# Choosing 16 of 33 key blocks with two rounds of maximum-of-eight and replacement instead of a 33 by 33 comparison

## The chip, the core and the metric

The kernel runs on one core of one Trainium2 chip. The metric is device time in microseconds (us) of one execution. Engines are called PE (the matrix engine; PEld is its weight load), DVE (vector), ACT (scalar), POOL (GpSimd) and SP (the engine that only issues transfers).

## What is computed

The reference is one inference step of a two-layer decoder trunk: a prompt of 512 tokens and a group of 8 sample sequences with 4 new tokens each, which share the weights. Layer 0 mixes a gated convolution with retention, layer 1 is sparse attention with three branches, and each is followed by a feed-forward network with a convolution. The change sits in the sparse attention of the sample group. There each query sees 2048 past keys. They are first scored in compressed form (127 overlapping blocks), those probabilities are summed into 33 selection blocks of 64 keys, and the 16 blocks of the highest score are attended to:

```
def select_blocks(p, q_pos, n_slc):
    overlap = jnp.asarray(cmp_to_slc(p.shape[-1], n_slc))
    imp = jnp.einsum("bgjtn,nm->bgtm", p, overlap)
    blk = jnp.arange(n_slc)[None, :]
    cur = (q_pos // SLC_BLOCK)[:, None]
    causal = blk <= cur
    forced = (blk == 0) | (blk == cur) | (blk == cur - 1)
    score = jnp.where(causal, imp + jnp.where(forced, FORCE_BONUS, 0.0), NEG_INF)
    _, idx = lax.top_k(score, min(SLC_TOPN, n_slc))
```

The kernel doesn't gather the chosen blocks. It scores all 2048 keys, adds -1e30 to those of blocks that are not chosen, and takes the softmax over all.

## The kernel before

All products run in two or three passes of fp32 parts (a high and a low part of each operand). Weights stream through a ring of four pieces. The program is one instruction stream per engine, written out by hand, and the streams meet at semaphores. The order of work around the change is therefore fixed by the text of five functions: `NSA_SP`, `NSA_PE`, `NSA_ACT`, `NSA_DVE`, `NSA_POOL`. Each has an inner function `pair(r)` (SP: `key_pages`), which handles two of the eight sample sequences, so there are pairs 0 to 3 (r is 0 to 3), from about 1055 us to 1366 us of the span.

What one pair does, in PE's order:

- **Compression.** `compress(v, b)` (lines 768 to 772) multiplies eight chunks of cached rows by the compression weights, six products of 512 columns for each chunk, 48 in all. It is called for keys of both sequences ("ck0", "ck1"), then values ("cv0", "cv1"). ACT makes the high part of a chunk (`high`, L985) and DVE the low part (`low`, L1171), from pages that lie in `slots`.
- **Compressed scores** (L795), whose softmax ends in `pc`; then the sum over heads ("J", L800), which DVE copies into `pj` (L1221).
- **Selection on DVE**, lines 1222 to 1234, one instruction after another, each waiting for the one before: the score (L1222 to L1224), the rank of each block by comparing all 33 with all 33 (L1228 to L1233), and the mask `rank_a` (L1234). Lines 1235, 1236, 1171 and 1240 follow, four small jobs that stand ahead of the mask's use in DVE's stream.
- **Scores of all keys** on PE beside it: L822 (32 products, needs the selected-key pages, "slc_k"), L826 and L827 (new keys; the last of L827 increments "ss1"), L832 (window keys, "ws"). DVE adds the mask to the scores while it moves them out of PSUM ("sv", L1245, needs ss1 and the mask), then L1249 and the maximum (L1250).
- **`compress(1, 1)`** ("cv1") waits on PE for sv, because it writes the same banks of PSUM.
- **The tail**: transposes of the probabilities (L839 to L853), the compressed values (L809), and the weighted sums of values `weigh` (L866). These need the pages of selected values, "slc_v".

SP issues a page (128 KB) at a time, in this order for a pair: slc_k after ck0 and ck1; 24 pages of cmp_k of the next pair after ss0 and ss1; then it waits for cv1 and issues 8 pages of slc_v and the last 8 of cmp_k. POOL issues cmp_v at the pair's start, 16 pages of slc_v after cv0 and 8 more after cv1, and the window rows. In lines:

```
after("ss1")
load_pages(sp, "cmp_k", 1, pages)
...
after("cv1")
load_pages(sp, "slc_v", 3, pages[0:4], landed=half_in)
```

DVE ran pairs 0 to 2 as a loop (`with ve.Fori(0, 3)`, L1281) and pair 3 written out.

Of the kernel before, what the change touches and what calls it, by code (L numbers as in the profile page):

```python
# [16 lines left out]
ALU = mybir.AluOpType  # L17
ACT = mybir.ActivationFunctionType
AX = mybir.AxisListType
# [17 lines left out]
NSLC = 33  # L37
TOPN = 16
W = 512
NEG = -1e30  # L40
ALPHA = 4.0 ** 0.25
EPS = 1e-5
CW = 2 + SEQ + NB * (2 + NT)
# [61 lines left out]
def layout_consts():  # L105

    c = {}
    c["ident"] = np.eye(128)
    c["mean_d"] = np.full((128, 128), 1.0 / D)
    c["mean_h"] = np.full((128, 128), 1.0 / 128)  # L110
    pos = np.concatenate([np.arange(SEQ), np.tile(PAST + np.arange(NT), NB)]).astype(np.float32)
    inv = (np.float32(10000.0) ** (-np.arange(64, dtype=np.float32) / np.float32(64))).astype(np.float32)
    ang = (pos[None, :] * inv[:, None]).astype(np.float32).astype(np.float64)
    c["rope_cos"] = np.concatenate([np.cos(ang)] * 2)
    c["rope_sin"] = np.concatenate([-np.sin(ang), np.sin(ang)])
    swap = np.zeros((128, 128))
    swap[(np.arange(128) + 64) % 128, np.arange(128)] = 1.0
    c["swap"] = swap
    lg = np.log1p(-np.exp2(-5.0 - np.arange(RH)))
    scale = 128 ** -0.5  # L120
    m, n = np.arange(128)[:, None], np.arange(128)[None, :]
    c["decay"] = np.concatenate([np.where(n >= m, np.exp(g * np.maximum(n - m, 0)), 0) * scale for g in lg], 1)
    c["qdec"] = np.concatenate([np.tile(np.exp((np.arange(128) + 1.0) * g) * scale, (128, 1)) for g in lg], 1)
    c["kdec"] = np.stack([np.exp((127.0 - np.arange(128)) * g) for g in lg], 1)
    t = np.arange(NS)
    same = (t[:, None] // NT) == (t[None, :] // NT)
    dt = t[None, :] - t[:, None]
    ds_ = np.concatenate([np.where(same & (dt >= 0), np.exp(g * np.maximum(dt, 0)), 0) * scale for g in lg], 1)
    c["decay_s"] = np.pad(ds_, ((0, 96), (0, 0)))
    c["qdec_s"] = np.concatenate([np.tile(np.exp((t % NT + 1.0) * g) * scale, (128, 1)) for g in lg], 1)  # L130
    c["kdec_s"] = np.pad(np.stack([np.exp((NT - 1.0 - t % NT) * g) for g in lg], 1), ((0, 96), (0, 0)))
    c["seq_of"] = np.pad((t[:, None] // NT == np.arange(NB)[None, :]).astype(float), ((0, 96), (0, 0)))

    row = np.arange(128)
    rb, rgp, rg2, rj, rt = row // 64, row // 32 % 2, row // 16 % 2, row // 4 % 4, row % 4
    c["causal"] = np.where(n <= m, 0.0, NEG)
    blk = np.arange(32)[None, :] * 16 + 31
    tok = (np.arange(4)[None, :] * 128 + np.arange(128)[:, None])[:, :, None]
    ok = (blk[None] <= tok) & (np.arange(32) < NCP - 1)[None, None]
    c["cmp_mask"] = np.where(ok, 0.0, NEG).reshape(128, 128)  # L140
    c["cmp_valid"] = ok.astype(float).reshape(128, 128)
    sel = np.zeros((128, 3, 128))
    for br in range(3):
        sel[br * 16 + rgp * 8 + rj * 2 + rg2, br, row] = 1.0
    c["head_of_row"] = sel.reshape(128, 384)
    pair, b2, tt = t // 8, t // 4 % 2, t % 4
    c["token_of_row"] = ((b2[None, :] == rb[:, None]) & (tt[None, :] == rt[:, None])).astype(float)
    key = (rb * 4 + rgp * 2 + rg2) * 4 + rt
    c["heads_sum"] = (key[:, None] == key[None, :]).astype(float)
    j = np.arange(NSLC)  # L150
    c["bonus"] = np.tile(np.where((j == 0) | (j >= NSLC - 2), 1e4, 0.0), (128, 1))
    c["earlier"] = np.tile((j[None, :] < j[:, None]).astype(float).reshape(1, -1), (128, 1))
    fm = np.zeros((128, 4, NS))
    for r in range(4):
        own = (pair[None, :] == r) & (b2[None, :] == rb[:, None]) & (tt[None, :] <= rt[:, None])
        fm[:, r] = np.where(own, 0.0, NEG)
    c["fresh_mask"] = fm.reshape(128, 128)
    c["win_mask"] = np.where(np.arange(32)[None, :] > rt[:, None], 0.0, NEG)
    return {k: np.ascontiguousarray(v, dtype=np.float32) for k, v in c.items()}
# [2 lines left out]
CONSTS = layout_consts()  # L162

KEEP = ["ident", "mean_d", "causal", "cmp_mask", "cmp_valid", "head_of_row", "token_of_row", "heads_sum",
        "bonus", "earlier", "fresh_mask", "win_mask"]
EARLY = ["mean_h", "rope_cos", "rope_sin", "swap", "decay", "qdec", "kdec", "decay_s", "qdec_s", "kdec_s", "seq_of"]

VECS = [("sconv", 16), ("gn_g", 4), ("ln_g", 32), ("ln_b", 32), ("fconv", 2 * FC * 4), ("pe", 32)]
# [2 lines left out]
def build(nc, A):  # L171
    ctx = ExitStack()
    with ctx:
        def sem(name):
            return ctx.enter_context(nc.semaphore(name))
# [33 lines left out]
        def alloc(n, base=None):  # L209
            b = top if base is None else base  # L210
            b[0] += n
            return span(F, b[0] - n, n)
# [28 lines left out]
        K = {}  # L241
        at = 0
        for k in KEEP:
            n = CONSTS[k].shape[1]
# [20 lines left out]
        for k in EARLY:  # L265
            n = CONSTS[k].shape[1]
# [180 lines left out]
        sc_s = alloc(2048 + NS, e)  # L447
# [3 lines left out]
        qb = alloc(256, e).rearrange("p (b g n) -> p b g n", b=2, g=2)  # L451
        pc = alloc(128, e)
        pj = alloc(136, e)
        score, rank_a, rank_b = alloc(NSLC), alloc(NSLC), alloc(NSLC)
        pt_all = alloc(23 * 128, e).rearrange("p (t n) -> p t n", t=23)
        cmpx = sc_s[:, 0:NSLC * NSLC].rearrange("p (m n) -> p m n", m=NSLC)
        assert e[0] <= RING_AT + 7 * 1024, e[0] - RING_AT
        pt_s = [pt_all[:, t, :] for t in range(16)]
        pt_w = [pt_all[:, 16 + t, :] for t in range(4)]
# [25 lines left out]
        class Units:  # L485
# [3 lines left out]
            def done(self, eng, name, R, u):  # L489
# [10 lines left out]
        XP = Steps(sem("smp_pe"), ["ck0", "ck1", "k20", "k21", "sc", "cv0", "J", "v20", "ss0", "ss1", "ws", "cv1",  # L500
                                   "tc", "ts0", "ts1", "tw", "ts2", "ts3", "v21", "pv1", "po"])
        XD = Steps(sem("smp_dve"), ["pre0", "pre1", "kc0", "kc1", "cmx", "crc", "cp", "pre2", "pj", "im", "sc1", "sc2",
                                    "eq", "tri", "r1", "gt", "r2", "rk", "mk", "cf", "pg", "vc0", "sv", "sf", "smx",
                                    "wv", "wf", "wmx", "src", "sfa", "sP", "wrc", "wfa", "wP", "pre3", "ts0", "ts1", "vc1",
                                    "pv", "ov"])
        XA = Steps(sem("smp_act"), ["B0", "h0", "B1", "h1", "ce", "B2", "h2", "se", "we", "B3", "h3", "tc", "tw", "ts2", "ts3"])
# [533 lines left out]
        def NSA_DVE(ve, take, lo):  # L1040
# [144 lines left out]
            def pair(r, last):  # L1185
# [9 lines left out]
                def step(name, op):  # L1195

                    op.then_inc(XD.sem, 1)
                    ve.wait_ge(XD.sem, XD.at(name, r))
# [24 lines left out]
                step("sc1", ve.tensor_tensor(score, score, pj[:, 4:136].rearrange("p (m n) -> p m n", n=4)[:, :, 0], ALU.add))  # L1223
                step("sc2", ve.tensor_tensor(score, score, K["bonus"], ALU.add))  # L1224

                other = score.unsqueeze(1).to_broadcast([128, NSLC, NSLC])
                own = score.unsqueeze(2).to_broadcast([128, NSLC, NSLC])
                step("eq", ve.tensor_tensor(cmpx, other, own, ALU.is_equal))  # L1228
                step("tri", ve.tensor_tensor(cmpx, cmpx, K["earlier"].rearrange("p (m n) -> p m n", m=NSLC), ALU.mult))
                step("r1", ve.tensor_reduce(rank_a, cmpx, AX.X, ALU.add))  # L1230
                step("gt", ve.tensor_tensor(cmpx, other, own, ALU.is_gt))
                step("r2", ve.tensor_reduce(rank_b, cmpx, AX.X, ALU.add))
                step("rk", ve.tensor_tensor(rank_a, rank_a, rank_b, ALU.add))  # L1233
                step("mk", ve.tensor_scalar(rank_a, rank_a, TOPN - 0.5, NEG, ALU.is_gt, ALU.mult))  # L1234
                step("cf", ve.tensor_copy(s_fac[:, 0:1].unsqueeze(1), growv[:, 0:1, bass.ds(r, 1)]))
                ve.tensor_scalar(pc[:, 0:NCMP], pc[:, 0:NCMP], s_fac[:, 0:1], None, ALU.mult).then_inc(XD.sem, 1)

# [40 lines left out]
                        op = ve.tensor_copy(dst.rearrange("p j (b t) -> p b j t", b=2), src[64 * h:64 * h + 64, :, g, h, :, :])  # L1278
                op.then_inc(XD.sem, 1)

            with ve.Fori(0, 3) as r:  # L1281
                pair(r, False)
            pair(3, True)
            lo(PB["out1"], 0, None)
            for u in range(2):
                ve.wait_ge(att_hi, u + 1)
# [663 lines left out]
        def _(ve):  # L1950
# [170 lines left out]
            def norm(r, name):  # L2121
# [4 lines left out]
                def first_rows(m):  # L2126

                    ve.wait_ge(pieces, PB[name] + (m + 1) * pp)
                    whole = x_rows if r == 2 else as_f32(xhs)
                    ve.scalar_tensor_tensor(out=half(y[:, m, :]), in0=half(whole[:, m, :]), scalar=float(ALPHA), in1=pset(m),  # L2130
                                            op0=ALU.mult, op1=ALU.add).then_inc(freed[m], 1)
                    ve.wait_ge(freed[m], SB[name] + 1)
                    if r == 2:
                        ve.sem_inc(ln_first, 1)
                        return
                    ve.scalar_tensor_tensor(out=y[:, m, :], in0=as_f32(xls[:, m, :]), scalar=float(ALPHA), in1=y[:, m, :],
                                            op0=ALU.mult, op1=ALU.add).then_inc(ln_first, 1)

                def shifted(m):

                    if r == 2:
                        ve.scalar_tensor_tensor(out=y[:, m, :], in0=x_rows[:, m, :], scalar=float(ALPHA), in1=shift,
                                                op0=ALU.mult, op1=ALU.subtract).then_inc(ln_w, 1)
                        ve.wait_ge(ln_w, 12 * r + 2 * (m - 2) + 1)
                        ve.sem_inc(ln_w, 1)
                        return
                    ve.scalar_tensor_tensor(out=y[:, m, :], in0=as_f32(xls[:, m, :]), scalar=float(ALPHA), in1=shift,
                                            op0=ALU.mult, op1=ALU.subtract).then_inc(ln_w, 1)
                    ve.wait_ge(ln_w, 12 * r + 2 * (m - 2) + 1)
                    ve.scalar_tensor_tensor(out=y[:, m, :], in0=as_f32(xhs[:, m, :]), scalar=float(ALPHA), in1=y[:, m, :],  # L2150
                                            op0=ALU.mult, op1=ALU.add).then_inc(ln_w, 1)
# [403 lines left out]
```

## Time and profile before

| what | us |
|---|---|
| median of 3 runs | 1846.49 |
| lowest and highest of them | 1843.77, 1852.25 |
| the profiled execution's own time | 1849.84 |
| its span | 1848.3 |
| PE busy | 1735.4 (94% of the span) |
| DVE busy | 1022.1 (55%) |
| ACT busy | 694.2 (38%) |
| POOL busy | 402.0 (22%) |

The busy share of PE says that matmuls lie nearly everywhere; it does not say how many of them waited or ran at the lower of its two clocks. That is read from single stages. Times inside the program are counted from the span's start.

### The profile page before, as it was taken

The page shows a single profiled execution, that of the slowest core. Times are in us where ns is not written, and L with a number is a line of the kernel's source. Part 1 is how long each engine was busy: PE and PEld are TensorE (multiplying, and loading weights), DVE is VectorE, ACT ScalarE, POOL GpSimd, SP SyncE. Part 2 cuts the span into 40 slices and gives each one's busy share as a digit, 9 for nine tenths or more (in the row PEclk, how much of TensorE's full clock was granted, in tenths as well). Part 3 has the DMA queues.
Part 4 walks back from the last instruction along what each step waited for, and adds up shares of the span by engine and source line. Part 5 has one row for each costly group of instructions (what it writes and reads, how often), then busy time and mean ns, then how long its engine had stood idle before and what let it go on. Part 6 is the DMA issues. An engine that isn't in the chain of part 4 may idle for free.

```text
span 1848.3 us, 35693 instructions
## 1 busy us (share of the span) xinstructions
PE 1735.4 (94%) x13422; PEld 1579.3 (85%) x13422; DVE 1022.1 (55%) x1536; ACT 694.2 (38%) x1271; POOL 402.0 (22%) x644
## 2 busy tenths in 40 slices
PE   8999988999999998999888889898889999999997
PEld 8999888999999998998555557575579999999997
DVE  3356478545454536224888665646647655444445
ACT  3222224333333223232677645544443433333223
POOL 0006236000000214001000164445606200000114
PEclk9999799999999999998999999998989999999999
DMA  6221131322223223314000088888832222223232
GB/s 263 91 69 58 35 109 48 107 89 91 83 88 90 84 82 107 99 65 155 16 1 1 19 290 263 292 275 254 289 105 80 74 90 91 82 88 93 83 91 73
DMA packets 90930, 206.26 MB, mean 112 GB/s; under 512 B 13353, under 2 KB 52810, under 8 KB 90066
## 3 DMA queue, kind: packets, MB, share of 16 engines
q1 hardware_dynamic: 73026, 145.00, 24.6%
q0 software_dynamic: 16800, 54.76, 8.9%
q10 hardware_dynamic: 1008, 5.16, 0.7%
q8 instruction: 68, 1.11, 0.3%
q14 instruction: 28, 0.23, 0.0%
HBM read 188.10 MB, written 16.76 MB: 111 GB/s over the span
## 4 chain that ended last, share of the span: by engine, by line
PE 81%; DVE 11%; ACT 2%; issue 2%; SPq 2%; DMA 1%; DVEq 0%; ACTq 0%
PE ps L1424 55%; PE ps L1439 6%; PE ps L768 3%; PE ps L769 3%; PE ps L697 2%; PE ps L711 2%; PE ps L771 2%; SPq L532 1%; PE ps L772 1%; DVE rest L1132 1%; DVE slots L2179 1%; DVE piece_parts L1954 1%; PE ps L866 1%; PE ps L687 1%; DVE x_parts L2187 1%
## 5 line engine op out<-in xcount | busy, mean ns | idle before, releaser
L1424 PE MATMUL ps<-x_parts,piece_parts 128*128 128x272 f32 x5952 | 759.2, 290 | 7.8 <-DVE x_parts L1968 7.7
L1424 PEld LDWEIGHTS ps<-x_parts,piece_parts 128*128 128x128 f32 x5952 | 754.0, 190 | 11.0 <-DVE piece_parts L1954 7.7
L1954 DVE TENSOR_TENSOR piece_parts<-ring,piece_parts 128x1024 fp32r<-128x1024 f32 (+1 forms) x200 | 255.9, 1285 | 243.3 <-ACT piece_parts L1722 239.1
L1722 ACT ACTIVATE piece_parts<-ring 128x1024 fp32r<-128x1024 f32 (+1 forms) x200 | 205.7, 1031 | 154.0 <-DMA ring<-in_w_down 99.6
L1424 PE MATMUL ps<-big_parts,piece_parts 128*128 128x272 f32 x1568 | 250.9, 292 | 6.4 <-DVE big_parts L1287 6.4
L1424 PEld LDWEIGHTS ps<-big_parts,piece_parts 128*128 128x128 f32 x1568 | 219.1, 192 | 8.4 <-issue 8.1
L985 ACT ACTIVATE chunk_hi<-slots 128x512 fp32r<-128x512 f32 x128 | 78.8, 627 | 136.9 <-PE ps L771 136.9
L768 PE MATMUL ps<-chunk_hi,x_parts 128*128 128x512 f32 x256 | 106.6, 417 | 20.7 <-DVE ring L1249 11.9
L1171 DVE TENSOR_TENSOR slots_low<-slots,chunk_hi 128x512 fp32r<-128x512 f32 x128 | 86.3, 690 | 70.9 <-ACT chunk_hi L985 70.5
L1424 PE MATMUL ps<-hidden_parts,piece_parts 128*128 128x272 f32 x592 | 122.0, 288 | 0.0
L2429 POOL COPY slots<-slots 128x2 f32 (+1 forms) x44 | 9.6, 218 | 447.1 <-ACT slots L1913 446.9
L769 PE MATMUL ps<-chunk_hi,big_parts 128*128 128x512 f32 x256 | 103.8, 406 | 0.0
L1439 PE MATMUL ps<-x_parts,piece_parts 128*128 128x272 f32 x576 | 83.2, 303 | 13.7 <-DVE piece_parts L1954 7.9
L1439 PE MATMUL ps<-big_parts,piece_parts 128*128 128x272 f32 x608 | 93.0, 290 | 1.6 <-DVE piece_parts L1954 1.6
L1439 PEld LDWEIGHTS ps<-x_parts,piece_parts 128*128 128x128 f32 x576 | 78.1, 199 | 18.2 <-DVE piece_parts L1954 9.2
L1424 PEld LDWEIGHTS ps<-hidden_parts,piece_parts 128*128 128x128 f32 x592 | 93.0, 189 | 0.0
L2283 DVE TENSOR_SCALAR slots<-slots,rest 128x560 f32<-128x560 f32 x44 | 25.2, 572 | 114.1 <-ACT slots L1913 76.9
L1439 PEld LDWEIGHTS ps<-big_parts,piece_parts 128*128 128x128 f32 x608 | 84.0, 188 | 2.3 <-DVE piece_parts L1954 2.0
L768 PEld LDWEIGHTS ps<-chunk_hi,x_parts 128*128 128x128 f32 x256 | 50.5, 197 | 40.4 <-issue 19.0
L1921 ACT ACTIVATE slots<-slots 128x512 f32<-128x512 f32 x44 | 27.8, 632 | 134.0 <-DVE slots L2286 134.0
L697 PEld LDWEIGHTS ps<-rest,slots 128*128 128x128 f32 x320 | 35.8, 146 | 49.4 <-DVE slots L1147 46.7
L2286 DVE SCALAR_TENSOR_TENSOR slots<-slots,rest 128x560 f32<-128x560 f32 x88 | 70.6, 802 | 12.6 <-DVE slots L2286 4.8
(322 smaller groups left out, 2312.2 us busy)
## 6 DMA issues: line engine op xcount, KB each, us to landing
ring<-in_w_up SPq DMA_DIRECT2D x88, 512.0 KB, 3.4
ring<-in_w_in SPq DMA_DIRECT2D x48, 512.0 KB, 3.5
ring<-in_w_down SPq DMA_DIRECT2D x32, 512.0 KB, 3.5
slots<-in_cmp_k SPq DMA_DIRECT2D x128, 128.0 KB, 2.8
slots<-in_cmp_v POOLq DMA_DIRECT2D x128, 128.0 KB, 2.6
slots<-in_slc_k SPq DMA_DIRECT2D x128, 128.0 KB, 6.0
slots<-in_slc_v POOLq DMA_DIRECT2D x96, 128.0 KB, 2.6
ring<-in_w_out SPq DMA_DIRECT2D x16, 512.0 KB, 3.5
```

Of the source, the lines that this page charges most:

```text
L697: mm = pe.transpose(ps[:, 5 + g2, kt * 128:(kt + 1) * 128], prob[:, br, 512 * g2 + kt * 128:512 * g2 + (kt + 1) * 128], K["ident"])
L711: mm = pe.matmul(out[g2], v_nat_p[:, br, kt, vc[g2]], pt[:, 4 * g2 + kt, :], start=br == 0 and kt == 0, stop=False)
L768: pe.matmul(dst[part], w1_h[:, v, wc[part]], high, start=c == 0, stop=False)
L769: pe.matmul(dst[part], w1_l[:, v, wc[part]], high, start=False, stop=False)
L771: pe.matmul(dst[0], w1_h[:, v, wc[0]], low, start=False, stop=c == 7).then_inc(chunk_free, 1)
L985: act.activation(chunk_hi[c % 4], rows[:, c, :, :], ACT.Copy).then_inc(chunk_high, 1)
L1171: ve.tensor_tensor(low_rows[:, c, :, :], rows[:, c, :, :], as_f32(chunk_hi[c % 4]), ALU.subtract).then_inc(chunk_low, 1)
L1424: mm = pe.matmul(ps[:, 2 * psum_set + h, 0:HT], split[slot][w_part][:, k * 128:(k + 1) * 128], rhs(k)[v_part][:, TOK[h]], start=start and ...
L1439: mm = pe.matmul(ps[:, bank, 0:HT], split[slot][w_part][:, k * 128:(k + 1) * 128], rhs(k)[v_part][:, TOK[h]], start=start and n == 0 and w ...
L1722: act.activation(split[s][0][:, 0:size], raw[s][:, 0:size], ACT.Copy).then_inc(w_hi, 1)
L1954: ve.tensor_tensor(split[s][1][:, 0:size], raw[s][:, 0:size], as_f32(split[s][0][:, 0:size]), ALU.subtract).then_inc(w_lo, 1)
L2286: ve.scalar_tensor_tensor(out=c, in0=a[:, q:q + CO], scalar=w[:, q:q + 1], in1=c, op0=ALU.mult, op1=ALU.add).then_inc(fd.sem, 1)
```

## The change

The comparison goes, and with it the constant `earlier` (1089 columns in each of 128 partitions) that broke ties. In its place `max` takes the eight largest of the 33 scores, `match_replace` overwrites them with -1e30, and both are done once more. A score that is still above -5e29 is then not chosen and gets -1e30 in the mask. DVE's loop over pairs 0 to 2 is written out as well.

```
-    c["earlier"] = np.tile((j[None, :] < j[:, None]).astype(float).reshape(1, -1), (128, 1))
...
-        score, rank_a, rank_b = alloc(NSLC), alloc(NSLC), alloc(NSLC)
+        score, rank_a, best = alloc(NSLC), alloc(NSLC), alloc(8)
...
-                other = score.unsqueeze(1).to_broadcast([128, NSLC, NSLC])
-                own = score.unsqueeze(2).to_broadcast([128, NSLC, NSLC])
-                step("eq", ve.tensor_tensor(cmpx, other, own, ALU.is_equal))
-                step("tri", ve.tensor_tensor(cmpx, cmpx, K["earlier"].rearrange("p (m n) -> p m n", m=NSLC), ALU.mult))
-                step("r1", ve.tensor_reduce(rank_a, cmpx, AX.X, ALU.add))
-                step("gt", ve.tensor_tensor(cmpx, other, own, ALU.is_gt))
-                step("r2", ve.tensor_reduce(rank_b, cmpx, AX.X, ALU.add))
-                step("rk", ve.tensor_tensor(rank_a, rank_a, rank_b, ALU.add))
-                step("mk", ve.tensor_scalar(rank_a, rank_a, TOPN - 0.5, NEG, ALU.is_gt, ALU.mult))
+                step("top0", ve.max(out=best, in_=score))
+                step("out0", ve.match_replace(out=score, in_to_replace=best, in_values=score, imm_value=TAKEN))
+                step("top1", ve.max(out=best, in_=score))
+                step("out1", ve.match_replace(out=score, in_to_replace=best, in_values=score, imm_value=TAKEN))
+                step("mk", ve.tensor_scalar(rank_a, score, TAKEN / 2, NEG, ALU.is_gt, ALU.mult))
...
-            with ve.Fori(0, 3) as r:
-                pair(r, False)
-            pair(3, True)
+            for r in range(4):
+                pair(r, r == 3)
```

DVE's stream in pair 3, from the score to the mask, before:

```order
L1224 TENSOR_TENSOR rest<-rest 128x33
L1228 TENSOR_TENSOR ring<-rest 128x1089
L1229 TENSOR_TENSOR ring<-ring,rest 128x1089
L1230 TENSOR_REDUCE rest<-ring 128x33
L1231 TENSOR_TENSOR ring<-rest 128x1089
L1232 TENSOR_REDUCE rest<-ring 128x33
L1233 TENSOR_TENSOR rest<-rest 128x33
L1234 TENSOR_SCALAR rest<-rest 128x33
L1235 COPY rest<-rest 128x1
```

and the same stretch now, with the lines of the changed file (six fewer):

```order
L1223 TENSOR_TENSOR rest<-rest 128x33
L1225 MAX rest<-rest 128x8
L1226 MATCH_REPLACE rest<-rest 128x33
L1227 MAX rest<-rest 128x8
L1228 MATCH_REPLACE rest<-rest 128x33
L1229 TENSOR_SCALAR rest<-rest 128x33
L1230 COPY rest<-rest 128x1
```

Six instructions became four; all else in the stretch stands as it did. `rest` holds the small tiles, `ring` the 33 by 33 comparison.

DVE's stream at the start of pair 0, in the loop before:

```order
L1281 UNCONDITIONAL_BRANCH
L1281 ISA
L1171 TENSOR_TENSOR slots_low<-slots,chunk_hi_60 128x16x32
L1170 REGISTER_ALU
L1171 TENSOR_TENSOR slots_low<-slots,chunk_hi_61 128x16x32
L1170 REGISTER_ALU
```

and now:

```order
L1170 TENSOR_TENSOR slots_low<-slots,chunk_hi_60 128x16x32
L1170 TENSOR_TENSOR slots_low<-slots,chunk_hi_61 128x16x32
L1170 TENSOR_TENSOR slots_low<-slots,chunk_hi_62 128x16x32
```

The loop's branch and the register arithmetic ahead of each wait are gone, and the body stands three times more, so that DVE's stream has 1022 rows where it had 973. The streams of PE, ACT, POOL and SP keep their order; one transfer, `rest<-in_keep`, shrinks from 2466 to 1377 columns.

## Rows read from the trace of the kernel before

**Rows 1.** The page: busy time of the engines, and the share of DMA by slices.

```profile
PE 1735.4 (94%) x13422; PEld 1579.3 (85%) x13422; DVE 1022.1 (55%) x1536; ACT 694.2 (38%) x1271; POOL 402.0 (22%) x644
...
DMA  6221131322223223314000088888832222223232
```

**Rows 2.** The chain that ended last, pair 0: start us, us, what.

```profile
1095.90 1.31 DVE ring L1228
...
1102.77 0.19 DVE rest L1234
...
1104.51 2.21 DVE ring L1245
...
1107.99 0.43 PE ps L768
...
1111.27 0.23 PE ps L768
...
1119.65 0.25 PE ps L772
```

**Rows 3.** Waits, 1050 to 1366 us: us in total, times, longest.

```profile
PEld ps L768 <- issue: 19.0, 10, 6.9
...
PE ps L768 <- DVE ring L1249: 11.9, 3, 6.0
...
PE ps L768 <- DVE ring L1245: 5.8, 1, 5.8
```

**Rows 4.** DVE's timeline, pair 3: start us, us, instruction.

```profile
1324.50 0.29 DVE L1222 TENSOR_REDUCE rest<-ring 128x33 f32<-128x132 f32 x1
...
1325.31 1.29 DVE L1228 TENSOR_TENSOR ring<-rest 128x1089 f32<-128x1089 f32 x1
...
1331.94 0.20 DVE L1233 TENSOR_TENSOR rest<-rest 128x33 f32<-128x33 f32 x1
1332.17 0.18 DVE L1234 TENSOR_SCALAR rest<-rest 128x33 f32<-128x33 f32 x1
1332.39 0.15 DVE L1235 COPY rest<-rest 128x1 f32<-128x1 f32 x1
...
1333.71 2.28 DVE L1245 TENSOR_TENSOR ring<-ps,rest 128x2048 f32<-128x2048 f32 x1
```

**Rows 5.** PE's timeline, pair 3; in brackets the idle time before.

```profile
1324.30 1.92 PE L822 MATMUL ps<-slots,ring 128*32 128x512 f32 x16 [1.54 <-DMA slots<-in_slc_k]
...
1329.06 0.21 PE L827 MATMUL ps<-big,ring 128*32 128x32 f32 x2
1329.08 1.05 PE L832 MATMUL ps<-big,ring 128*32 128x512 f32 x7
1336.13 0.79 PE L768 MATMUL ps<-chunk_hi,x_parts 128*128 128x512 f32 x1 [6.00 <-DVE ring L1249]
```

**Rows 6.** PE's timeline, pairs 1 and 2.

```profile
1182.01 0.79 PE L768 MATMUL ps<-chunk_hi,x_parts 128*128 128x512 f32 x1 [3.35 <-DVE ring L1249]
...
1248.64 2.46 PE L822 MATMUL ps<-slots,ring 128*32 128x512 f32 x16 [2.02 <-DMA slots<-in_slc_k]
...
1260.19 0.79 PE L768 MATMUL ps<-chunk_hi,x_parts 128*128 128x512 f32 x1 [2.50 <-DVE ring L1249]
```

**Rows 7.** SP's timeline: issue of pages, pairs 0 to 3.

```profile
1100.32 17.65 SPq L532 DMA_DIRECT2D slots<-in_cmp_k  x24
1120.12 3.95 SPq L532 DMA_DIRECT2D slots<-in_slc_v  x8
...
1177.99 18.53 SPq L532 DMA_DIRECT2D slots<-in_cmp_k  x24
1197.40 3.95 SPq L532 DMA_DIRECT2D slots<-in_slc_v  x8
...
1257.04 16.72 SPq L532 DMA_DIRECT2D slots<-in_cmp_k  x24
1274.63 3.95 SPq L532 DMA_DIRECT2D slots<-in_slc_v  x8
...
1350.50 4.33 SPq L532 DMA_DIRECT2D slots<-in_slc_v  x8
```

**Rows 8.** PE's timeline, tails of pairs 0, 1 and 3.

```profile
1129.72 1.95 PE L866 MATMUL ps<-slots,ring 128*32 128x128 f32 x64 [0.87 <-DMA slots<-in_slc_v]
...
1204.27 5.37 PE L866 MATMUL ps<-slots,ring 128*32 128x128 f32 x128 [2.15 <-DMA slots<-in_slc_v]
...
1358.57 5.61 PE L866 MATMUL ps<-slots,ring 128*32 128x128 f32 x128
```

**Rows 9.** Windows: the stretch, busy us of each engine, granted clock, DMA share, GB/s.

```profile
1335.00:1340.00 5.00, 3.87 (x9) 3.11 (x10) 4.09 (x4) 0.63 (x1) 2.92 (x5) 0.52 0.94 327
```

More of the change, by code:

```diff
@@ L40 @@
 NEG = -1e30
+TAKEN = -1e30
 ALPHA = 4.0 ** 0.25
@@ L164 @@
 KEEP = ["ident", "mean_d", "causal", "cmp_mask", "cmp_valid", "head_of_row", "token_of_row", "heads_sum",
-        "bonus", "earlier", "fresh_mask", "win_mask"]
+        "bonus", "fresh_mask", "win_mask"]
 EARLY = ["mean_h", "rope_cos", "rope_sin", "swap", "decay", "qdec", "kdec", "decay_s", "qdec_s", "kdec_s", "seq_of"]
@@ L453, in build @@
         pj = alloc(136, e)
-        score, rank_a, rank_b = alloc(NSLC), alloc(NSLC), alloc(NSLC)
+        score, rank_a, best = alloc(NSLC), alloc(NSLC), alloc(8)
         pt_all = alloc(23 * 128, e).rearrange("p (t n) -> p t n", t=23)
-        cmpx = sc_s[:, 0:NSLC * NSLC].rearrange("p (m n) -> p m n", m=NSLC)
         assert e[0] <= RING_AT + 7 * 1024, e[0] - RING_AT
@@ L502, in build @@
         XD = Steps(sem("smp_dve"), ["pre0", "pre1", "kc0", "kc1", "cmx", "crc", "cp", "pre2", "pj", "im", "sc1", "sc2",
-                                    "eq", "tri", "r1", "gt", "r2", "rk", "mk", "cf", "pg", "vc0", "sv", "sf", "smx",
+                                    "top0", "out0", "top1", "out1", "mk", "cf", "pg", "vc0", "sv", "sf", "smx",
                                     "wv", "wf", "wmx", "src", "sfa", "sP", "wrc", "wfa", "wP", "pre3", "ts0", "ts1", "vc1",
```

## The prediction

> **What bounds the kernel now.** I read the page first. PE is busy for 94% of the span, DVE for 55% [rows 1]. So DVE sets the pace only where PE waits for it, and a shorter DVE instruction is worth nothing elsewhere. In the slices of the sample stage the transfers are at eight tenths, four times the level around them [rows 1]: whatever comes earlier there may meet a transfer that doesn't.
>
> Next, the chain that ended last, in pair 0. It runs through DVE from the comparison (1095.90) to the mask (1102.77), on to the masked scores (L1245, 1104.51 to 1106.72), and then into PE's `compress(1, 1)`, which ends at 1119.90 [rows 2]. Then the waits: PE stood before L768 for L1249 (the instruction whose start marks the end of L1245) 11.9 us in three pairs and for L1245 5.8 us in the fourth, 17.7 us in all [rows 3]. By pair this is 5.8, 3.35, 2.50 and 6.00 us [rows 3, 5, 6]. These waits are all that the change can shorten at first hand.
>
> Last, who else feeds that point. L1245 needs the mask and also ss1, the last product of L827. In pair 3 ss1 was there at 1329.06 + 0.21 = 1329.27 [rows 5], and L1245 began at 1333.71 [rows 4]. So 4.4 us of the delay is DVE's own, and no more can be won there.
>
> **What DVE saves.** From L1228 to L1234 it takes 1332.17 - 1325.31 = 6.86 us: five instructions of 1.29 us, one of 0.20 and six gaps of about 0.03 [rows 4]. In their place stand four instructions on 33 or 8 columns. No row shows `max` or `match_replace`. Their nearest rows are the 33-column instructions (0.18 and 0.20 us) and the reduction over 132 columns (0.29); the lower bound is a one-column copy (0.15), the upper one an instruction over 1089 columns (1.29) [rows 4]. I take 0.25 each, a little above the 33-column rows, since a maximum has eight values to give out: 4 x (0.25 + 0.03) = 1.1 us, between 0.7 and 5.3. DVE's section shrinks by 5.8 us a pair (1.6 to 6.2), 23 us over four. That sum is not the gain.
>
> One rule speaks against the edit. The Trainium skill, "VectorE: DVE Perf Modes", section "The TRN2 errata", says that each instruction that reads SBUF pays a fixed extra latency whatever its size, and advises tiles of 512 elements or more. The rows agree as to the latency (33 columns cost 0.20 us, 33 times as many 1.29 [rows 4]), and four short instructions are still cheaper than five long ones.
>
> **What of it reaches PE.** From L1234 to L1245 DVE needs 1333.71 - 1332.17 = 1.54 us for its small jobs [rows 4]. In pair 3 the mask's path would be ready at 1325.31 + 1.1 + 1.54 = 1327.95, and L1245 then waits for ss1, until 1329.3. PE starts 2.42 us after L1245 (1336.13 - 1333.71 [rows 4, 5]), so at 1331.7 instead of 1336.1. L832 ends at 1329.08 + 1.05 = 1330.13 [rows 5], so PE still waits 1.5 us. That remainder has nothing to do with DVE's section and I take it for every pair: the waits 5.8, 3.35, 2.50 and 6.0 lose 4.3, 1.85, 1.0 and 4.5 us, 11.7 together. Since ss1 ends last, the price of the new instructions is covered: they may cost 1.35 us more in pair 3 before they show.
>
> **The clock after the wait.** After the wait PE's products came every 0.43 us (L768 at 1107.99) and later every 0.23 (L768 at 1111.27) [rows 2]; in pair 3 the granted clock over that stretch was 0.52, the lower level of 1.2 GHz for nearly all of it [rows 9]. So the 48 products took 1119.90 - 1106.77 = 13.1 us in pair 0 where 48 x 0.233 = 11.2 would do. Idle times of 2.0 us and more were followed by slow products (2.46 us for sixteen L822 in pair 2 [rows 6]), one of 1.54 us was not (1.92 us [rows 5]). With 1.5 us left I take the clock to hold in most pairs, and the compression to need 11.4 us. That gives 1.7 us a pair in pairs 0 to 2 and 2.7 in pair 3, where it took longest, from 1336.1 to 1350.3 (SP starts after it [rows 7]); nothing if the clock falls anyway. At the end of cv1 the lead is then 6.0, 3.5, 2.6 and 7.2 us, 19.3 in all.
>
> **What the transfers take back.** After cv1 SP issues the value pages that the tail needs. But in pairs 0 to 2 SP is busy until then with 24 pages of cmp_k, released by ss0 and ss1, and those don't move. It ends at 1117.97, 1196.52 and 1273.76, and with some 0.87 us for reading page numbers the values start at 1118.8, 1197.4 and 1274.6, against 1120.12, 1197.40 and 1274.63 before [rows 7]. So the issue comes earlier by 1.3, 0 and 0 us. A little more comes from POOL: its 8 pages of slc_v do start with cv1, go into an earlier stretch, and leave SP's less company, which I put at up to 1 us of earlier landing. PE already waited for these pages (0.87 and 2.15 us in pairs 0 and 1 [rows 8]), and will wait longer; in pair 1 its last 128 products took 5.37 us, in slow clock, while 64 took 1.95 in pair 0 [rows 8]. I take the gains at the end of the pair as 2.0, 1.3 and 1.0 us for pairs 0 to 2 (each between 0 and the lead above). In pair 3 there is no cmp_k of a next pair: SP waits for cv1 alone, PE found the values there (no wait before L866 at 1358.57 [rows 8]), and all 7.2 us stay.
>
> **Smaller edits.** The loop written out saves a branch and register work. Pair 3 was already written out, and its section took as long as pair 0's (L1228 to L1234 6.86 and 6.87 us [rows 2, 4]): nothing. The constant is 0.56 MB less to load, on ACT's queue, early, when PE's products are fed by another: nothing; if the start were bound by it, it would give 1 or 2 us more.
>
> **The sum.** 2.0 + 1.3 + 1.0 + 7.2 = 11.5 us. The profiled execution took 1849.84, so 1838.3 by its count; it stands 3.35 us above the median of the runs, 1846.49, which gives 1835.0.
>
> **Rivals.**
>
> *Transfers take all but the last pair, and the clock falls in it too* (0 + 0 + 0 + 4.5 us: 1842). For it: SP's slc_v issue has no slack in pairs 1 and 2. Against: in pair 0 there is 1.3 us. It would read as no difference.
>
> *All is given back* (1846.5). The time that DVE frees is then all waited for at another place, such as pages of the last pair that PE found there only because it came late. For it: PE wanted slc_v at once 8 us after cv1. Against: that distance starts at cv1 and moves with it.
>
> *The change gives more* (19 us: 1827). If POOL's earlier pages let the others land early, pairs 0 to 2 keep their lead as well. For it: slack in the transfers before cv1's end; against: SP's order of issue.
>
> *Slower: DVE's written-out stream stalls on loading its own code.* A loop body that was fetched once now stands three times more. DVE has no wait in the trace that nothing explains, but PE has: ten such before L768, the longest 6.9 us [rows 3]. If each of the four pairs lost one such stall on DVE at a point where PE waits, the cost is 27.6 us, less 11.5: 1862.6. It decides from 2.9 us a pair. Against: pair 3, written out before, showed nothing of the kind. The Trainium skill, "Advanced Engine Details and Errata", section "ISA Cache", says that an engine's instruction cache has only two lines of 256 instructions, so that a long straight stream has to be fetched line by line where a short loop may stay inside. No run here shows such a stall on DVE.
>
> *The change doesn't do what it says.* That could be if the two rounds chose other blocks; the number of keys scored is 2048 either way, so the time would be the same.
>
> **Chances.** A measurement of this kernel can tell about 0.5% from no change, 9.2 us. The forecast and the richer case: 0.62, faster. Transfers take nearly all 0.23 and all given back 0.10: within 0.5%. The stall 0.05: slower. The range starts at the rich case, 1827 less a few us of spread between runs (1843.8 to 1852.3 before), and ends with the poorest of the likely ones, 1842 and as much: 1825 to 1844.
>
> **What would show it.** DVE: four new instructions of 0.2 to 0.3 us, and L1245's successor starting right after ss1. PE: the wait before `compress(1, 1)` 1.5 us in every pair, and products at 0.23 us pitch from its start in at least pairs 0 and 3. SP: slc_v issued straight behind cmp_k in pairs 0 to 2, and PE's wait before L866 longer there than now. From the first ck0 to the end of the last pair, 11.5 us less; all other stages as long as before. I am wrong if a new instruction takes over 0.6 us, if the clock falls after the 1.5 us wait in pair 3, or if slc_v lands much earlier or later against the end of cv1 than I take.

## The result, and the profile after

| what | before | changed |
|---|---|---|
| median of 11 runs, us | 1846.49 | 1840.84 |
| lowest and highest, us | 1843.66, 1852.25 | 1836.08, 1844.77 |
| the profiled execution, us | 1849.84 | 1841.60 |
| its span, us | 1848.3 | 1840.0 |

The ratio is 0.9969, 95% interval [0.9961, 0.9977]: a gain of 5.7 us (4.2 to 7.2), where 11.5 were forecast. By the bound of 0.5% named in the prediction it counts as no difference. The time lies in the forecast's range, but half of the gain is missing.

The page of the changed kernel, busy time and shares of the chain that ended last; the first line answers to [rows 1]:

```profile
PE 1725.0 (94%) x13422; PEld 1573.3 (86%) x13422; DVE 999.3 (54%) x1536; ACT 694.7 (38%) x1271; POOL 403.6 (22%) x644
...
PE 78%; DVE 10%; SPq 4%; DMA 3%; issue 3%; ACT 2%; ACTq 0%; DVEq 0%; POOL 0%; POOLq 0%
```

DVE lost 22.8 us of busy time, close to the forecast 23. SP's queue (SPq), that is the issuing of transfers, is now 4% of the chain. The same line of the page before:

```profile
PE 81%; DVE 11%; ACT 2%; issue 2%; SPq 2%; DMA 1%; DVEq 0%; ACTq 0%
```

The chain in pair 0, between the scores and the weighted sums, answers to [rows 2]: start us, us, what.

```profile
1112.36 1.17 SPq L531
...
1116.48 0.33 SPq L531
...
1121.60 0.33 SPq L531
```

It now runs through SP's list of cmp_k pages, where it ran through DVE's comparison and the compression, and it does so in pairs 1 and 2 too. Before, it did so in pair 2 alone (from 1257.04), while pairs 0 and 1 went through DVE. [rows 2] showed pair 0 only, and the prediction drew on no other, so it didn't see that in pair 2 DVE was already off the path.

DVE's timeline, pair 3, from the score to the move out of PSUM, answers to [rows 4]:

```profile
1324.72 0.20 DVE L1223 TENSOR_TENSOR rest<-rest 128x33 f32<-128x33 f32 x1
1324.95 0.20 DVE L1225 MAX8 rest<-rest 128x8 f32<-128x33 f32 x1
1325.18 0.10 DVE L1226 MATCH_VALUE_LOAD rest<-rest 128x8 f32 x1
1325.26 0.18 DVE L1226 MATCH_REPLACE8 rest<-rest 128x33 f32<-128x33 f32 x1
1325.48 0.20 DVE L1227 MAX8 rest<-rest 128x8 f32<-128x33 f32 x1
1325.71 0.09 DVE L1228 MATCH_VALUE_LOAD rest<-rest 128x8 f32 x1
1325.79 0.18 DVE L1228 MATCH_REPLACE8 rest<-rest 128x33 f32<-128x33 f32 x1
1326.00 0.18 DVE L1229 TENSOR_SCALAR rest<-rest 128x33 f32<-128x33 f32 x1
...
1329.32 2.29 DVE L1240 TENSOR_TENSOR ring<-ps,rest 128x2048 f32<-128x2048 f32 x1 [1.66 <-PE ps L826]
```

The selection takes 1326.00 - 1324.95 = 1.05 us instead of 6.86. `match_replace` is two instructions on the chip. In the last row the bracket says that DVE stood idle for 1.66 us until L826, the product of ss1: DVE no longer sets the time of this step.

PE's timeline at `compress(1, 1)` of pairs 0 and 3 and at the tail of all four pairs, answers to [rows 5, 6, 8]:

```profile
1104.85 0.50 PE L767 MATMUL ps<-chunk_hi,x_parts 128*128 128x512 f32 x1 [1.59 <-DVE ring L1240]
...
1331.75 0.49 PE L767 MATMUL ps<-chunk_hi,x_parts 128*128 128x512 f32 x1 [1.67 <-DVE ring L1244]
...
1127.57 5.39 PE L865 MATMUL ps<-slots,ring 128*32 128x128 f32 x128 [4.14 <-DMA slots<-in_slc_v]
...
1205.28 5.77 PE L865 MATMUL ps<-slots,ring 128*32 128x128 f32 x128 [5.21 <-DMA slots<-in_slc_v]
...
1278.88 6.50 PE L865 MATMUL ps<-slots,ring 128*32 128x128 f32 x128 [3.53 <-DMA slots<-in_slc_v]
```

The waits before the compression are 1.6 to 1.7 us, and its first product takes 0.5 instead of 0.79 us: it starts at the upper clock (granted 1.00 in the windows below). But in the first three pairs PE now stands 3.5 to 5.2 us before the weighted sums, waiting for the values, where it stood 0.9 to 2.2 [rows 8].

SP's timeline, pairs 0, 1 and 3, answers to [rows 7]:

```profile
1102.60 18.12 SPq L531 DMA_DIRECT2D slots<-in_cmp_k  x24
1121.60 3.96 SPq L531 DMA_DIRECT2D slots<-in_slc_v  x8
...
1179.22 18.41 SPq L531 DMA_DIRECT2D slots<-in_cmp_k  x24
1198.52 3.95 SPq L531 DMA_DIRECT2D slots<-in_slc_v  x8
...
1343.44 4.33 SPq L531 DMA_DIRECT2D slots<-in_slc_v  x8
```

The last product of pair 0's compression, in PE's timeline:

```profile
1115.93 0.41 PE L771 MATMUL ps<-slots_low,x_parts 128*128 128x512 f32 x1
```

The compression ended at 1116.34 (48 products in 11.5 us from 1104.85), but SP was still issuing cmp_k until 1120.72 and came to the values at 1121.60, 5.3 us after it. Before, it was there 0.2 us after the compression's end (1120.12 against 1119.90). That is where most of pair 0's lead went.

Windows of the changed kernel over the compressions of pairs 0 and 3 (first and last row, cut 0.2 us before the end of the last product) and over the three stretches of 128 products, answers to [rows 9]; the columns are the stretch, busy us of PE, PEld, DVE, ACT and POOL, granted clock, DMA share and GB/s:

```profile
1104.80:1116.10 11.30, 11.26 (x48) 8.96 (x49) 8.75 (x16) 6.45 (x9) 5.63 (x10) 1.00 0.99 332
1127.50:1133.00 5.50, 5.39 (x128) 5.15 (x128) 0.00 (x0) 0.00 (x0) 0.00 (x0) 0.68 0.66 201
1205.20:1211.00 5.80, 5.72 (x128) 5.22 (x128) 0.00 (x0) 0.00 (x0) 0.00 (x0) 0.62 0.57 169
1278.80:1285.40 6.60, 6.50 (x128) 5.84 (x128) 0.00 (x0) 0.00 (x0) 0.00 (x0) 0.56 0.63 201
1331.70:1343.00 11.30, 11.25 (x48) 8.97 (x49) 8.66 (x16) 6.45 (x9) 5.62 (x10) 1.00 0.65 223
```

The compression is at full clock, 2.4 GHz. The products behind the grown wait are not: their granted clock of 0.56 to 0.68 is a mixture of the two levels with much of 1.2 GHz in it, and they took 5.4 to 6.5 us. The clock accounts for all of that: busy time times granted clock is 5.39 x 0.68 = 3.7, 5.77 x 0.62 = 3.6 and 6.50 x 0.56 = 3.6 us.

The length of each pair, from its first ck0 product to the next pair's (for pair 3 to the end of its last transpose), and their sum, for every run that follows:

| profiled run | pair 0 | pair 1 | pair 2 | pair 3 | sum |
|---|---|---|---|---|---|
| before | 76.6 | 78.2 | 76.1 | 78.3 | 309.2 |
| changed | 75.7 | 78.4 | 74.4 | 70.3 | 298.8 |
| before, again | 76.3 | 77.8 | 76.9 | 75.4 | 306.3 |
| changed, again | 78.1 | 79.3 | 75.2 | 69.8 | 302.4 |
| changed, third time | 76.5 | 78.5 | 76.1 | 70.4 | 301.5 |
| new selection in pair 3 only | 75.2 | 77.4 | 78.3 | 70.2 | 301.2 |
| new selection in pairs 0 to 2 only | 78.0 | 76.2 | 74.8 | 76.2 | 305.1 |
| old selection, loop written out | 75.8 | 79.0 | 78.2 | 76.8 | 309.9 |
| changed, three compares added | 74.8 | 75.1 | 73.2 | 74.4 | 297.6 |
| changed, values issued first | 69.6 | 71.9 | 69.9 | 69.7 | 281.0 |
| the same, again | 70.7 | 74.1 | 73.6 | 69.3 | 287.7 |
| before, values issued first | 76.7 | 75.9 | 76.3 | 76.2 | 305.1 |
| changed, filler products | 75.9 | 81.6 | 74.4 | 73.0 | 304.8 |

In the first two profiles the stage is 10.5 us shorter and begins 2.2 later (its first product at 1057.9 instead of 1055.7); together that is the 8.3 us between the spans. Single executions differ by some us in a pair, so medians decide and the pairs tell where.

### The profile page after: what moved, and what is told of

The parts are those of the page before. It is cut to its first block, busy times and chain, and to the rows that moved or that the text cites. A ratio compares the mean times of both kernels' runs of the same rounds, so it can differ in the third digit from the quotient of the medians.

```text
span 1840.0 us, 35455 instructions
## 1 busy us (share of the span) xinstructions
PE 1725.0 (94%) x13422; PEld 1573.3 (86%) x13422; DVE 999.3 (54%) x1536; ACT 694.7 (38%) x1271; POOL 403.6 (22%) x644
## 4 chain that ended last, share of the span: by engine, by line
PE 78%; DVE 10%; SPq 4%; DMA 3%; issue 3%; ACT 2%; ACTq 0%; DVEq 0%; POOL 0%; POOLq 0%
PE ps L1418 55%; PE ps L1433 6%; SPq L531 4%; PE ps L767 2%; PE ps L768 2%; PE ps L696 2%; PE ps L710 2%; DVE rest L1131 1%; DMA slots<-in_slc_k 1%; DVE piece_parts L1948 1%; DVE slots L2173 1%; DMA slots<-in_slc_v 1%; PE ps L865 1%; PE ps L770 1%; PE ps L771 1%
## 5 line engine op out<-in xcount | busy, mean ns | idle before, releaser
L1433 PEld LDWEIGHTS ps<-x_parts,piece_parts 128*128 128x128 f32 x576 | 79.5, 202 | 19.3 <-DVE piece_parts L1948 9.1
```

Source lines behind the costliest of these rows:

```text
L1433: mm = pe.matmul(ps[:, bank, 0:HT], split[slot][w_part][:, k * 128:(k + 1) * 128], rhs(k)[v_part][:, TOK[h]], start=start and n == 0 and w ...
```

## The experiments

Theory: pair 3 keeps its lead, pairs 0 to 2 lose theirs because SP comes to the values late. Rivals: the gain is spread over all pairs and something else costs as much, the written-out loop costs, or the first profile misled.

**Both kernels once more.** No edit. They give the spread, and a second and third profile.

> The kernel before, unchanged, for a second profile. What is to be told apart is whether the profiled execution that the prediction was built on was a typical one. Theory (the profiled execution of before was dear in the sample stage, above all in pair 3, where the clock fell in the compression and in the tail): the stage from pair 0's first compression product to pair 3's last transpose takes 303 to 307 us here, against 308.9 in that profile. Rival (the profile was typical and the shortfall of the change is in other stages): 308 to 310 us. Ratio 1.000 either way.

> The changed kernel, unchanged, for a second profile: ratio 0.997. Theory: the sample stage takes about 298 to 300 us as in the first profile after (298.4), with 0 to 2 us won in each of pairs 0 to 2 and the rest in pair 3. Rival (the stage gains 10 us and the stages before it lose 2 to 4): the first compression product again comes about 2 us later than in the kernel before.

> The changed kernel beside the two others, a third profile: ratio 0.9960 to 0.9980, pairs 0 to 2 at 74 to 79 us, pair 3 at about 70.

Before again: 1847.75 us, ratio 1.0008 [0.9995, 1.0022]. Changed: 1841.09, 0.9973 [0.9961, 0.9985], and 1840.24, 0.9965 [0.9952, 0.9978]. The small gain is real and repeats. The 2.2 us at the start of the stage don't: its first product came at 1056.1 in the former and at 1054.0 and 1055.4 in the latter two. The pattern repeats too: waits of 5.0, 5.4 and 3.7 us for values in the second profile and of 4.7, 4.7 and 3.9 in the third, pair 3 near 70 us each time. The first profile of before was dear in pair 3: 78.3 us, where five profiles with the old selection there give 75.4 to 78.3. One expectation missed: the second profile of the changed kernel was to take 298 to 300 us in this stage and took 302.4.

**One part alone: new selection in pair 3, or in pairs 0 to 2.** Both write the loop out and keep the constant. The first is

```
+                if r == 3:
+                    step("eq", ve.max(out=best, in_=score))
+                    step("tri", ve.match_replace(out=score, in_to_replace=best, in_values=score, imm_value=TAKEN))
...
+                else:
...
+                    step("eq", ve.tensor_tensor(cmpx, other, own, ALU.is_equal))
...
```

and the second has

```
+                if r < 3:
```

> The new selection in pair 3 alone; pairs 0 to 2 keep the old one, all written out. Theory (SP's queue takes the lead back in pairs 0 to 2): this keeps most of what the whole change brings, 4 to 5 us of 5.7, ratio 0.9973 to 0.9980, and PE's wait before the last compression falls from 6.0 to about 1.6 us in pair 3 only. Rival (each pair gives its share): a quarter to a third of the gain, 1.5 to 2 us, ratio 0.999.

> The new selection in pairs 0 to 2, the old one in pair 3. Theory: 0 to 2 us are won, ratio 0.999 to 1.000; PE's wait before the compression falls to 1.6 us in pairs 0 to 2, and its wait before the weighted sums for slc_v grows by about as much as was won, to 3.5 to 5 us. Rival: 4 us, ratio 0.998.

Pair 3 only: 1839.12 us, 0.9962 [0.9951, 0.9973]. Pairs 0 to 2 only: 1846.22 us, 0.9997 [0.9983, 1.0011]. So pair 3's share is 7.0 us (5.0 to 9.0) and that of the three others together 0.5 us (from a gain of 3.1 to a loss of 2.0). Pair 3 alone gives all that the whole change gives, where 4 to 5 us of the 5.7 had been expected of it. The waits before the compression say that each edit was where it should be. This is the kernel with pairs 0 to 2, PE's timeline of pairs 0, 1, 2 and of pair 3's compression:

```profile
1103.72 0.50 PE L769 MATMUL ps<-chunk_hi,x_parts 128*128 128x512 f32 x1 [1.59 <-DVE ring L1254]
...
1126.59 6.53 PE L867 MATMUL ps<-slots,ring 128*32 128x128 f32 x128 [4.31 <-DMA slots<-in_slc_v]
...
1203.62 5.37 PE L867 MATMUL ps<-slots,ring 128*32 128x128 f32 x128 [3.31 <-DMA slots<-in_slc_v]
...
1277.73 6.06 PE L867 MATMUL ps<-slots,ring 128*32 128x128 f32 x128 [2.62 <-DMA slots<-in_slc_v]
...
1334.20 0.79 PE L769 MATMUL ps<-chunk_hi,x_parts 128*128 128x512 f32 x1 [3.76 <-DVE ring L1258]
```

The lead was made (1.59 us instead of 5.8) and given back at the values, in wait and in slow products.

The kernel with the new selection in pair 3 only shows a limit to that reading. PE's timeline of its pair 2, behind a compression that PE had stood 5.84 us for:

```profile
1279.37 5.52 PE L867 MATMUL ps<-slots,ring 128*32 128x128 f32 x128
```

Here the products were slow with no wait right ahead of them.

**The loop alone.** Old selection, DVE's pairs 0 to 2 written out:

```
-            with ve.Fori(0, 3) as r:
-                pair(r, False)
-            pair(3, True)
+            for r in range(4):
+                pair(r, r == 3)
```

> The old selection with DVE's loop over pairs 0 to 2 written out, nothing else. Theory: no difference, ratio 0.9990 to 1.0010. Rival (the longer stream costs fetches or the loop cost something): over 2 us either way.

1846.08 us, 0.9991 [0.9975, 1.0006]: nothing, at most 4.6 us of gain or 1.1 of loss. If DVE's code stalls anywhere, it costs no time. The edit isn't separated from a gain of a few us, but the run with the new selection in pairs 0 to 2 had the loop written out too and gained nothing.

**Values first.** If SP's order is what holds the values back, SP must come to them at once when 16 pages of cmp_k stand ahead of them and 16 behind, instead of 24 and 8. The edit to the changed kernel, and the same to the kernel before:

```
-                pages = page_numbers(sp, r, 1, 0, half, ahead=1)
-                after("ss1")
-                load_pages(sp, "cmp_k", 1, pages)
...
             load_pages(sp, "slc_v", 3, pages[4:8], 4, landed=half_in_late)
             if not last:
-                pages = page_numbers(sp, r, 1, half, half, ahead=1)
-                load_pages(sp, "cmp_k", 1, pages, half)
+                pages = page_numbers(sp, r, 1, ahead=1)
+                load_pages(sp, "cmp_k", 1, pages)
```

> The changed kernel, and SP issues the 16 pages of cmp_k for the second sequence of the next pair behind slc_v, all at once, instead of 8 of them ahead of it after ss1. Theory (in pairs 0 to 2 slc_v is late because SP is still busy with 24 pages): SP is free before cv1 ends, issues slc_v right behind it, PE's wait for slc_v before the weighted sums falls from 3.5 to 5.4 us to under 1.5, their products come at full clock, and pairs 0 to 2 take about 4 us less each; 10 to 14 us less than the changed kernel, ratio 0.989 to 0.992. Rival (the transfers themselves are the limit, not SP's order): slc_v lands no more than 1 us earlier or cmp_k is late in its place, ratio 0.996 to 0.998.

> The same new order of SP's issues with the old selection. Theory: SP was about on time for the old cv1 in pair 0 and 1 to 2 us late in pairs 1 and 2, so this alone brings 2 to 6 us, ratio 0.997 to 0.999, and the selection on top of it is worth much more than without it (b1 against b2 8 to 14 us, against 5.7). Rival (order and selection are independent): b1 lies 5 to 6 us under b2.

> The changed kernel with slc_v ahead of the second half of cmp_k, once more for a tighter interval and a second profile: ratio 0.986 to 0.990, each pair 69.5 to 72 us, no wait for slc_v over 1.5 us. If the first time was a lucky state of the clock: above 0.992.

With the new selection: 1824.41 us, 0.9879 [0.9857, 0.9901], and again 1827.34, 0.9886 [0.9866, 0.9906]. With the old one: 1842.26 us, 0.9966 [0.9952, 0.9980]. The order alone gives 4 us by the medians and 6 by the ratio, the selection alone 5.7, the two together 19 to 22. In this order the selection is worth 1842.26 - 1824.41 = 17.9 us (15 to 16 by the ratios of the two runs), not far below the 19.3 us of lead that the prediction had at the end of cv1. It is more than was expected: 8 to 14 us between these two kernels. SP's timeline, pair 0, with the new selection:

```profile
1097.86 12.62 SPq L531 DMA_DIRECT2D slots<-in_cmp_k  x16
1111.82 3.99 SPq L531 DMA_DIRECT2D slots<-in_slc_v  x8
1117.11 9.77 SPq L531 DMA_DIRECT2D slots<-in_cmp_k  x16
```

and PE's timeline, pairs 0 and 1, of the same:

```profile
1100.11 0.50 PE L764 MATMUL ps<-chunk_hi,x_parts 128*128 128x512 f32 x1 [1.59 <-DVE ring L1237]
...
1118.61 3.88 PE L862 MATMUL ps<-slots,ring 128*32 128x128 f32 x128
...
1189.84 1.95 PE L862 MATMUL ps<-slots,ring 128*32 128x128 f32 x64
1192.09 1.95 PE L862 MATMUL ps<-slots,ring 128*32 128x128 f32 x64 [0.29 <-DMA slots<-in_slc_v]
```

The compression ran from 1100.11 to 1111.59, and SP was at the values 0.2 us later. In these pairs the wait is gone but for 0.3 us, the clock holds, and the products take 3.9 us. This kernel is faster than both of the case.

**DVE later again.** Three compares of 33 with 33 that nobody reads (3.9 us) ahead of the mask, in the changed kernel:

```
                 step("out1", ve.match_replace(out=score, in_to_replace=best, in_values=score, imm_value=TAKEN))
...
+                step("pad0", ve.tensor_tensor(cmpx, other, own, ALU.is_equal))
+                step("pad1", ve.tensor_tensor(cmpx, other, own, ALU.is_equal))
+                step("pad2", ve.tensor_tensor(cmpx, other, own, ALU.is_equal))
```

> The changed kernel with three comparisons of 33 by 33 blocks put in ahead of the mask, whose result nobody reads: 3.9 us more on DVE in each pair. Theory (DVE's end is hidden behind ss1 for 1.1 to 1.7 us, and in pairs 0 to 2 behind SP's queue for 3 us and more): pairs 0 to 2 cost 0 to 1 us together and pair 3 about 2.3 us and up to 2 us more by the clock; ratio 0.998 to 0.9995. Rival (each pair pays what exceeds the cover by ss1): 4 times 2.3 us, ratio 1.001 to 1.002.

1844.55 us, 0.9987 [0.9971, 1.0003], beside 1840.2 to 1841.1 for the changed kernel: 15.6 us of added work on DVE cost some 4, with intervals that still overlap. PE's timeline, pair 0:

```profile
1104.50 0.80 PE L768 MATMUL ps<-chunk_hi,x_parts 128*128 128x512 f32 x1 [4.44 <-DVE ring L1246]
...
1127.53 2.21 PE L866 MATMUL ps<-slots,ring 128*32 128x128 f32 x64 [0.24 <-DMA slots<-in_slc_v]
```

The wait moved back to the compression (4.4 us), that at the values fell to 0.2. Pair 3 took 74.4 us instead of 70.2; pairs 0 to 2 were no longer than in the changed kernel, even shorter (this profile is of the quickest of its twelve runs, so how much shorter stays open). As far as this one profile tells, it makes no difference in pairs 0 to 2 on which side of the compression PE waits.

**Keeping PE busy through the wait.** To see what the fallen clock costs, 112 calls of a product whose result is overwritten (224 products as the rows count them) were put into pairs 0 to 2 ahead of the weighted sums; PE's last pair is written out for that.

```
+                for _ in range(fill):
+                    weigh(pt_c, NCMP, lambda b: vcc[:, b, :], start=True, stop=True)
                 weigh(pt_c, NCMP, lambda b: vcc[:, b, :], start=True)
```

> The changed kernel with work that nobody needs in PE's longer wait: in pairs 0 to 2 the first weighted sum (4 products of the compressed values) is done 28 times more and overwritten by the real one, 112 products, about 3.4 us; PE's last pair stands outside its loop and has none. Theory (part of what pairs 0 to 2 lost is the clock, which falls because PE now waits 3.5 to 5.4 us for slc_v): PE's wait for slc_v shrinks to 0 to 2 us, the 128 products behind it take 3.9 to 4.6 us instead of 5.4 to 6.5, the pairs end 1 to 2 us earlier, 3 to 6 us in all against the changed kernel run beside it, ratio 0.9940 to 0.9957. Rival (the landing of slc_v alone sets the end, and the clock costs nothing because the products then wait for later pages): no difference from the changed kernel, or the filler's own time on top.

1845.13 us, 0.9993 [0.9978, 1.0007], which is 4.9 us more than the changed kernel beside it: a miss. PE's timeline, pairs 0 and 1 and, last, pair 3, which has no filler:

```profile
1117.77 6.97 PE L865 MATMUL ps<-ring 127*32 127x128 f32 x230 [0.61 <-DVE ring L1238]
...
1126.22 3.70 PE L865 MATMUL ps<-slots,ring 128*32 128x128 f32 x128
...
1196.87 8.23 PE L865 MATMUL ps<-ring 127*32 127x128 f32 x231 [0.52 <-DVE ring L1238]
...
1206.58 2.16 PE L865 MATMUL ps<-slots,ring 128*32 128x128 f32 x69
...
1356.06 1.08 PE L865 MATMUL ps<-slots,ring 128*32 128x128 f32 x32 [3.31 <-DMA slots<-in_slc_v]
```

The filler was too long: its group took 6.5 to 8.2 us, twice the 3.4 that had been expected, since each call makes two products, and it ended no earlier than the values were there. It shows one thing all the same. Where PE came to them without a pause, the 128 products took 3.70 us (pairs 0 and 2) in place of 5.3 to 6.5, so the lower clock and not the data made them slow. That this could be turned into time was not shown. The last row is an exception to the pattern: 32 products behind a wait of 3.31 us took 1.08 us, at a granted clock of 1.00.

## Why the prediction was half right

- **What bounds, and what DVE saves: right.** The selection takes 1.05 us where 1.1 was forecast, six short instructions instead of the four expected. The Trainium skill, "VectorE: DVE Perf Modes", section "The TRN2 errata", has a fixed extra latency for each instruction that reads SBUF. The rows agree for 33 columns, which cost 0.18 to 0.20 us here too (1089 columns 1.29 us [rows 4]); the load of eight values cost only 0.09 to 0.10.
- **What reaches PE: right.** L1240 starts 0.1 us after ss1, and PE's wait is 1.59, 1.67, 1.67 and 1.67 us, forecast 1.5.
- **The clock holds in the compression: right.** 11.5 us at a granted clock of 1.00, forecast 11.4. The lead at the end of cv1 was there: counted from each pair's first product, the compression ended 5.7, 3.4, 6.5 and 6.7 us earlier in the first profile after than in the first before, where 6.0, 3.5, 2.6 and 7.2 were forecast. 15 to 18 us of it turn up as time when the values are issued first. Pair 2 had more to give than forecast. Its wait of 2.50 us [rows 6] is the lowest of five profiles with the old selection there (the others have 5.7 to 6.2), and in the first profile after the scores, too, came sooner there.
- **Pair 3: right, a little too large.** Forecast 7.2 us. Measured 7.0 (5.0 to 9.0) by the kernel with only that pair, 6.4 by the pairs' means (76.6 and 70.2). The 7.2 rested on an execution in which pair 3 was dear. The values are no longer all there: PE waits 0.9 and 0.7 us for them, at full clock.
- **What the transfers take back in pairs 0 to 2: wrong, and this is the step that failed.** 2.0 + 1.3 + 1.0 = 4.3 us were to stay; 0.5 did. The issue of the values went nearly as forecast. From each pair's first product it comes, as the mean of three profiles against two, 0.8, 0.2 and 1.8 us earlier; 1.3, 0 and 0 were forecast. What lacked was the price of the longer wait. The prediction said that PE "will wait longer" and had a row of the slow products at hand (5.37 us in pair 1 [rows 8]), but put no price on it. Behind waits of 2.6 to 5.4 us the 128 products took 5.3 to 6.5 us in all twelve cases (pairs 0 to 2 of the changed kernel's three profiles and of the one with the new selection in pairs 0 to 2), 5.9 on the mean. With the old selection there (before twice, new selection in pair 3 only, loop written out) they took 3.75 to 5.5, mean 4.5. That is 1.4 us a pair, 4.2 in three, as much as the 4.3 that were to stay. The pairs' own rows close the account: on the means of the same profiles the first of the 128 products came 0.7, 0.8 and 3.0 us earlier, 4.4 in all, and the pairs ended only 1.2 us earlier in all. So up to the products the 4.3 were there, and the slow products took most of them. Short waits between the products, which the old selection had more of, gave back about 1 us. That POOL's earlier pages gave the added microsecond isn't shown.
- **The loop and the constant: nothing, right.** The rival of a stall on DVE's code fell: 0.9991 with only the loop written out. Its price was misread: the 6.9 us [rows 3] are idle time of PEld, the weight load, ahead of 1336.12 in pair 3. That is the same gap as PE's 6.00 us for DVE [rows 5], and no stall of PE. (The body stood once in the loop and now stands three times: two copies more, not three.) The Trainium skill, "Advanced Engine Details and Errata", section "ISA Cache", gives an engine's instruction cache two lines of 256 instructions; no run here shows that the longer stream cost anything. The constant was not measured apart; its removal is in the 5.7 us and absent from the two kernels that change the selection in some pairs.
- **The rival closest to the truth** was that the transfers take all but the last pair, and at 1842 it gave nearly the measured time. Its mechanism was half of it: in pairs 0 to 2 nothing stayed, but the clock held in pair 3.

The account: forecast 11.5, measured 5.7 (4.2 to 7.2). 3.8 of the missing 5.8 us lie in pairs 0 to 2, 0.2 to 0.8 in pair 3, and the rest is within the intervals.

What stays open: in pairs 1 and 2 of the kernel with the new selection in pair 3 only, the 128 products were slow (5.35 and 5.52 us) though PE had waited no more than 0.6 us at a time between the compression and them. So the grown wait isn't the only thing that lowers the clock there. Nor is a wait of this length always followed by it, as pair 3 of the kernel with filler shows. That the slow products come from the wait rests on rows of four profiles and on the filler, not on a gain in time.

## What to carry to other kernels

Time saved ahead of a point where an in-order queue has to turn up reaches only as far as that queue has slack. Look up what it is doing at the moment when the faster engine will want it; here SP was at it 0.2 us after the compression, which is no slack at all. Follow the chain in every repetition of a stage and not only in the first. Price every wait that the saving makes longer twice, once for its length and once for the products behind it at the lower clock. Where two edits meet at one point, measure them together: 4 to 6 and 5.7 us apart became 19 to 22 jointly. And apply the change in one repetition of a stage alone, which tells more than the sum over all.

## What the runs showed of the hardware

- `max` over 33 columns of fp32 takes 0.20 us; `match_replace` is a load of the values (0.09 to 0.10 us) and the replacement (0.18).
- PE's waits of 1.6 to 1.7 us before the compression were followed by the upper clock in all pairs seen (48 products in 11.5 us, granted 1.00 where shown). Those of 2.6 to 5.4 us ahead of all 128 products of the weighted sums were followed by slow products, twelve times of twelve; one of 3.31 us in the midst of them (pair 3, filler) and one of 2.48 us ahead of them (pair 1, before again) were not. Behind a wait of 2.35 us before the compression (pair 1, new selection in pair 3 only) the first product still took 0.49 us, but the 48 took 13.0.
- SP issued 24 pages of cmp_k in 16.4 to 18.4 us, 0.7 to 0.8 us each, and 8 pages of slc_v in 3.95, 0.5 each. The load on the transfers doesn't tell the two apart: their DMA share was 1.04 over the later part of the former in pair 0 and 1.01 over the latter. Within the list of 24 in pair 0 most pages took 0.33 us at a distance of 0.52, and the ninth to fifteenth 0.65 to 1.9 us each. What held those up stays open, but a long list was a longer obstacle than the count of its instructions says.
